# GpSimd builds the even one-hot row sets of j; tile 3's output product ahead of the latents' transposes; the expert search in three parts

## The diff under test

GpSimd gets `spread_j` for even q, called behind the issue of gather 35 + q/2, and DVE's `spread_i` loses its comparison for them; TensorE waits for `oj_pool` on even q. `project(3, 0, 16)` moves ahead of `normed(1, 2)` on TensorE. From group 3's search on, `top_experts` is called in three parts, in slots 3, 5 and 7 of the group before, and ACT's `gates` in slot 8 (group 2's gates too).

```diff
--- before.py
+++ after.py
@@ -1112,6 +1112,18 @@
                 else:
                     hold("v_acc", r + 1 - TOPK * (XH - 1))

+            def spread_j(q):
+
+                t = DENSE[1] if q < 32 else DENSE[0]
+                if q % 32 == 0:
+                    pool.wait_ge(*since("picked_t", 1 if q < 32 else 2))
+                if q >= 2:
+                    pool.wait_ge(sem("g_mm"), q - 1)
+                for k in range(4):
+                    c = JP + 4 * (q % 32) + k
+                    ins = nc.gpsimd.tensor_scalar(OJ[0][:, k, :], iota_keys, PICKT[t][:, c:c + 1], None, ALU.is_equal)
+                ins.then_inc(sem("oj_pool"), 1)
+
             pool.wait_ge(sem("o_tp"), T)
             pool.wait_ge(sem("gdn_out"), T)
             for g in range(2 * PH):
@@ -1123,6 +1135,9 @@
                     pool.indirect_dma_start(ROW[r % RN], None, uv_rows,
                                             bass.IndirectOffsetOnAxis(ap=EXPERT[g % 3][:, s:s + 1], axis=0)) \
                         .then_inc(sem(f"row{r % RN}"), 16)
+                    position = r - (RN - 1) - 2 * TOPK
+                    if 0 <= position < 2 * TOPK:
+                        spread_j(2 * position)

         @block.scalar
         def _(act):
@@ -1287,7 +1302,7 @@
                         spread_j(2 * (TOPK * (g - 2) + s) + 1)
                         g_copy(2 * (TOPK * (g - 2) + s))
                         g_copy(2 * (TOPK * (g - 2) + s) + 1)
-                    if s == 6 and g + 1 < 2 * PH:
+                    if s == 8 and g + 1 < 2 * PH:
                         gates(g + 1)
                     for n in pairs_at(TOPK * g + s):
                         pair(n)
@@ -1348,26 +1363,29 @@
                 v.scalar_tensor_tensor(out=N2[t], in0=shape(H[:, t, :]), scalar=n2r[:, t:t + 1], in1=shape(LN2B),
                                        op0=ALU.mult, op1=ALU.mult).then_inc(sem("n2"), 1)

-            def sixteen(t, h, besti, short=False):
+            def sixteen(t, h, besti, short=False, first=True, second=True):

                 sc = SCORES[t][:, 256 * h:256 * (h + 1)]
                 half = lambda ap, w: ap[:, NK * w:NK * (w + 1)]
                 s8 = lambda ap, w, r: ap[:, TOPK * w + 8 * r:TOPK * w + 8 * r + 8]
-                for w in range(2):
-                    v.max(s8(TOPS, w, 0), half(sc, w))
-                v.drain()
-                for w in range(2):
-                    v.match_replace(half(SC2, w), s8(TOPS, w, 0), half(sc, w), LOWEST)
-                for w in range(2):
-                    v.max_index(s8(TOPI, w, 0), s8(TOPS, w, 0), half(sc, w))
-                v.drain()
-                for w in range(2):
-                    v.max(s8(TOPS, w, 1), half(SC2, w))
-                v.drain()
-                for w in range(2):
-                    v.max_index(s8(TOPI, w, 1), s8(TOPS, w, 1), half(SC2, w))
+                if first:
+                    for w in range(2):
+                        v.max(s8(TOPS, w, 0), half(sc, w))
+                    v.drain()
+                    for w in range(2):
+                        v.match_replace(half(SC2, w), s8(TOPS, w, 0), half(sc, w), LOWEST)
+                    for w in range(2):
+                        v.max_index(s8(TOPI, w, 0), s8(TOPS, w, 0), half(sc, w))
+                    v.drain()
+                    for w in range(2):
+                        v.max(s8(TOPS, w, 1), half(SC2, w))
+                    v.drain()
+                    for w in range(2):
+                        v.max_index(s8(TOPI, w, 1), s8(TOPS, w, 1), half(SC2, w))
+                if not second:
+                    return
                 c3 = lambda ap: ap.rearrange("p (i j) -> p i j", i=TOPK)
                 if short:
                     v.tensor_scalar(CAND[:, 0:TOPK], TOPS[:, TOPK:2 * TOPK], TOPS[:, 0:1], None, ALU.add)
@@ -1387,16 +1405,28 @@
                 v.drain()
                 v.max_index(besti[:, 8:16], BEST[:, 8:16], cand2)

-            def top_experts(g):
-
-                par, t = g % 2, tile_of(g)
-                dve.wait_ge(sem("scores"), QUERIES.index(("c" if t == 0 else "d", g % PH)) + 1)
-                sixteen(t, g % PH, BESTI)
+            def top_experts(g, part=None):
+
+                t = tile_of(g)
+                if part in (None, 0):
+                    dve.wait_ge(sem("scores"), QUERIES.index(("c" if t == 0 else "d", g % PH)) + 1)
+                if part != 2:
+                    sixteen(t, g % PH, BESTI, first=part != 1, second=part != 0)
+                if part in (None, 1):
+                    gate_args(g)
+                if part in (None, 2):
+                    experts(g)
+
+            def gate_args(g):
+
+                par = g % 2
                 v.tensor_copy(TOPIF, TOPI)
                 if g >= 2:
                     dve.wait_ge(sem("weight"), TOPK * (g - 1))
                 v.tensor_scalar(GATE[par], BEST, BEST[:, 0:1], None, ALU.subtract).then_inc(sem("gate_arg"), 1)
                 v.drain()
+
+            def experts(g):

                 v.tensor_scalar(BESTIJ[:, 0:TOPK], BESTI, 4, None, ALU.logical_shift_right)
                 v.tensor_scalar(BESTIJ[:, TOPK:], BESTI, TOPK - 1, None, ALU.bitwise_and)
@@ -1485,9 +1515,6 @@
                     c = 4 * (q % 32) + k
                     ins = v.tensor_scalar(OI[q % 2][:, k, :], iota_keys, PICKT[t][:, IP + c:IP + c + 1],
                                           PICKT[t][:, GP + c:GP + c + 1], ALU.is_equal, ALU.mult)
-                if q % 2 == 0:
-                    c = JP + 4 * (q % 32)
-                    ins = v.tensor_tensor(OJ[0], over_rows(iota_keys, 4), over_cols(PICKT[t][:, c:c + 4], NK), ALU.is_equal)
                 ins.then_inc(sem("oi"), 1)

             def dot(g, s):
@@ -1577,8 +1604,10 @@
                     if (g, s) == (0, 3):
                         normed(1)
                         normed(2)
-                    if g and s == 4 and g + 1 < 2 * PH:
-                        top_experts(g + 1)
+                    if (g, s) == (1, 4):
+                        top_experts(2)
+                    if 2 <= g < 2 * PH - 1 and s in (3, 5, 7):
+                        top_experts(g + 1, s // 2 - 1)
                     if g == 1:
                         pick(*PICKS[s])
                         if s == 13:
@@ -1687,8 +1716,7 @@
             def g_tile(q):

                 pe.wait_ge(sem("oi"), q + 1)
-                if q % 2:
-                    pe.wait_ge(sem("oj"), (q + 1) // 2)
+                pe.wait_ge(sem("oj" if q % 2 else "oj_pool"), q // 2 + 1)
                 if q >= 2:
                     pe.wait_ge(sem("g_copy"), q - 1)
                 for k in range(4):
@@ -1753,13 +1781,13 @@
             score(1)
             project(1, 8, 16)
             project(2, 0, 16)
+            project(3, 0, 16)
             normed(1, 2)
             normed(2, 2)
             query(2)
             score(2)
             query(3)
             score(3)
-            project(3, 0, 16)
             pe.wait_ge(sem("h_sum"), 3)
             for g in range(1, GATES_BY):
                 for s in range(TOPK):
```

## The computation

```python
h = x + concat([o_mla, o_gdn]) @ w_out
n2 = rmsnorm(h, ln2_w)
q = (n2 @ w_q).reshape(T, 8, 2, 128)               # the latents
scores = einsum('thpd,hpnd->thpn', q, sub_keys)    # 128 keys i, 128 keys j
s_top, i_top = top_k(scores, 16)
cand = s_top[:, :, 0, :, None] + s_top[:, :, 1, None, :]
f_s, f_i = top_k(cand.reshape(T, 8, 256), 16)      # expert = 128 * i + j
gates = softmax(f_s)
hid = gelu(einsum('td,ted->te', n2, u_tab[experts]))
h = h + einsum('te,ted->td', gates * hid, v_tab[experts])
return rmsnorm(h, final_norm_w)
```

## Where the time went without the edit

| | |
|---|---|
| median of 3 runs | 1821.5 us (1818.39 to 1823.81) |
| profiled execution, its own time | 1812.81 us |
| its span in the profile | 1810.9 us |
| busy, share of the span | PE 91%, DVE 66%, ACT 28%, POOL 23% |
| the chain that ended last | PE 75%, DVE 14%, DMA 3% |
| load of the second query weights (`WQ[1]`) | 4096 KB |

### Its profile

One profiled execution on the slowest core, in us unless ns is written; L12 is line 12 of the kernel. 1 busy time (PEld: TensorE's weight loads), 2 busy tenths in 40 slices (PEclk: granted clock), 3 DMA queues, 4 the chain that ended last, 5 costly groups with the idle time before them and its releaser, 6 DMA issues.

```text
span 1810.9 us, 20351 instructions
## 1 busy us (share of the span) xinstructions
PE 1646.6 (91%) x6986; PEld 1124.9 (62%) x6986; DVE 1187.9 (66%) x2718; ACT 504.6 (28%) x1217; POOL 424.3 (23%) x400
## 2 busy tenths in 40 slices
PE   6999799998869996786789999999999999999994
PEld 3444577788536775654666666666666666666651
DVE  4633443533478899868986667767666676666766
ACT  3214122222132232587842111112111121211212
POOL 0000735535013111111223221222222222222221
PEclk9999899999989998899899999999999999999997
DMA  9000000004148443378589999999999999999996
GB/s 336 1 1 1 1 1 1 1 1 158 64 164 343 184 147 116 119 277 348 188 326 391 376 417 374 380 403 378 401 377 380 412 372 401 382 361 409 386 357 268
DMA packets 80551, 452.74 MB, mean 250 GB/s; under 512 B 7360, under 2 KB 12736, under 8 KB 38976
## 3 DMA queue, kind: packets, MB, share of 16 engines
q0 software_dynamic: 36992, 268.46, 37.9%
q1 hardware_dynamic: 43456, 182.98, 25.8%
HBM read 440.92 MB, written 10.49 MB: 249 GB/s over the span
## 4 chain that ended last, share of the span: by engine, by line
PE 75%; DVE 14%; DMA 3%; issue 3%; ACT 2%; POOL 2%; DVEq 1%; ACTq 0%; SPq 0%; POOLq 0%
PE PS L1717 23%; PE PS L1731 23%; PE PS L764 5%; PE PS L909 3%; PE PS L1660 3%; PE PS L917 2%; DMA R<-in_uv_rows,SMALL 2%; PE PS L1702 2%; PE PS L921 2%; PE PS L1632 2%; DVE R L1497 2%; PE PS L1695 2%; PE PS L790 2%; DVE H L1523 1%; PE PS L774 1%
## 5 line engine op out<-in xcount | busy, mean ns | idle before, releaser
L1123 POOL DMA_INDIRECT R<-in_uv_rows,SMALL x256 | 280.8, 1097 | 1063.6 <-DVE H L1523 763.7
L1717 PE MATMUL PS<-MIXT,R 128*128 128x256 f32 x2048 | 458.3, 381 | 0.0
L1731 PE MATMUL PS<-R,R1B 128*128 128x512 f32 x1024 | 451.0, 594 | 5.7 <-DMA R<-in_peer_v 5.7
L1717 PEld LDWEIGHTS PS<-MIXT,R 128*128 128x128 f32 x2048 | 389.7, 191 | 77.6 <-issue 28.7
L1731 PEld LDWEIGHTS PS<-R,R1B 128*128 128x128 f32 x1024 | 195.2, 191 | 226.3 <-issue 216.4
L1523 DVE SCALAR_TENSOR_TENSOR H<-R,SMALL,H 128x1024 f32<-128x1024 f32 x224 | 286.7, 1280 | 4.2 <-ACT SMALL L1130 4.1
L1177 ACT ACTIVATE SMALL<-SMALL 128x1 f32<-128x1 f32 x256 | 52.0, 203 | 770.2 <-DVE SMALL L1497 770.0
L1497 DVE CUSTOM_DVE_ANT_1 R<-R,MIXT 128x1024 f32<-128x1024 f32 x128 | 156.6, 1223 | 115.2 <-DMA R<-in_uv_rows,SMALL 115.1
L1497 DVE CUSTOM_DVE_ANT_0 R<-R,R1B 128x1024 f32<-128x1024 f32 x128 | 156.2, 1221 | 92.1 <-DMA R<-in_uv_rows,SMALL 90.6
L1695 PE MATMUL PS<-R 128*128 128x128 f32 x512 | 75.2, 297 | 48.5 <-DVE R L1490 36.8
L1695 PEld LDWEIGHTS PS<-R 128*128 128x128 f32 x512 | 68.2, 205 | 66.6 <-DVE R L1490 42.5
(11 more groups left out here) (272 smaller groups left out, 1954.4 us busy)
## 6 DMA issues: line engine op xcount, KB each, us to landing
R<-in_u_keys SPq DMA_DIRECT2D x64, 1024.0 KB, 9.5
R<-in_peer_v SPq DMA_DIRECT2D x64, 1024.0 KB, 10.4
R1A<-in_peer_wq SPq DMA_DIRECT2D x2, 4096.0 KB, 23.8
g_spill<-R1A SPq DMA_DIRECT2D x2, 4096.0 KB, 17.8
CONST<-g_spill SPq DMA_DIRECT2D x16, 512.0 KB, 11.9
R1A<-in_w_in SPq DMA_DIRECT2D x4, 1152.0 KB, 10.2
R1A<-in_w_out SPq DMA_DIRECT2D x2, 2048.0 KB, 10.1
R<-in_uv_rows,SMALL POOLq DMA_INDIRECT x256, 9.1
```

The costliest lines, as they stand in the source:

```text
L1123: pool.indirect_dma_start(ROW[r % RN], None, uv_rows, bass.IndirectOffsetOnAxis(ap=EXPERT[g % 3][:, s:s + 1], axis=0)) \
L1717: ins = mm(PS[:, 4 + n % 4, 2 * P * i:2 * P * (i + 1)], u[:, i, k, :], N2TD[:, k, :], start=k == 0, stop=k == KD - 1)
L1731: ins = mm(PS[:, 2 * c + half, :], w[:, i, c, :], vd[:, i, 512 * half:512 * half + 512], start=False, stop=n == PAIRS - 1 and i == 1)
```

## On the chip

New time over old: 1.036, so slower.

| | before | after |
|---|---|---|
| median | 1820.0 us (4 runs, 1818.39 to 1823.81) | 1887.8 us (4 runs, 1881.2 to 1889.62) |
| span of the profiled execution | 1810.9 us | 1886.0 us |
| mean granted TensorE clock | 0.965 | 0.944 |
| from the first `g_tile` to the end of the last | 728.7 to 922.5 us | 738.0 to 999.5 us |

The ratio is 1.036 (95% interval 1.034 to 1.039): 68 us slower. The two profiled executions lie further apart, 75 us, because the one before took 1812.8 us, 7 less than its median, and the one after 1887.9.

What follows compares the result with a forecast made beforehand. No engine alone was full in the stage building the dense gate matrix, whose changes reach the end; +12 (loop) - 6 (split search) - 5 (group 3) + 5 (tile 3's product) = +6 us, 1827.5 us, between 1809 and 1844.

Steps and rivals of the forecast that it cites:

- The loop: Group 2: GpSimd's row set 2p waits through gather 35+p for v_sum of row 31+p; one turn 6.1 us against 5.06.
- The four comparisons: GpSimd in each turn of group 2: four 128x128 operations at 0.4 us each, with 0.1 us for the signal.
- `g_tile` and `v_sum`, counted at 0.9 and 1.75 us: TensorE's members of one turn in group 2, after gather and comparisons: 0.9 us and 1.75 us of the 6.1 us.
- Nine ordinary slots lose 1 us each: Group 2: about nine ordinary slots lose 1 us each to the turn; with the decode slot's 3 us, 12 us.
- The slot with the decode: Group 2: this slot loses 3 us more, counted within the 12 us of the loop.
- 5 us back in group 3: Group 3, where DVE sets the pace: removing DVE's comparisons gives 5 us back.
- The product of tile 3: Ahead of the latents' transposes: second query weights load while DVE waits for gathered rows; 3 to 8 us, less 1: +5 us.
- The split search: Six slots over which the top-expert search is spread cost near 42 us where they took 48: 6 us back.

## Looking back

### Why the prediction was wrong

The main cause of the 68 us is a loop through the program order of two engines. GpSimd made the row set for `g_tile(2p)` (the product of one-hot rows for step 2p) only behind the issue of a gather that waits for the `v_sum` of slot p - 1 (TensorE's addition of that slot's gathered v rows), and TensorE runs the `v_sum` of slot p behind `g_tile(2p)`. With the same comparisons called one gather earlier the kernel took 1812.8 us instead of 1887.8: 75 us hang on that order alone. GpSimd's row sets alone, put into the kernel before, cost 64 us of the 68.

- **The loop.** The prediction named it, with its members in the right order. That step held: the gather starts 0.8 us after `v_sum` and takes 1.0 us, close to the 0.8 and 0.94 of the sum.
- **The four comparisons, estimated at 1.7 us with the signal.** They took 3.24 us. The estimate, 0.4 us each, came from a tensor_tensor of the same size on GpSimd that took 0.455 us; the tensor_scalar has a median of 0.63 us (shortest 0.59), and with DVE's dot product beside it a set takes 3.24 us, where four times 0.6 is 2.4.
- **`g_tile` and `v_sum`, counted at 0.9 and 1.75 us.** The rows of the kernel before had 1.13 and 1.98 us for them; in the turn they took 1.13 and 1.72, so a turn at full clock is 0.8 + 1.0 + 3.24 + 0.1 + 1.13 + 1.72 = 8.0 us, against 6.1 forecast. Then the clock fell: in turns in which TensorE was idle for 4.3 us it ran partly at 1.2 GHz (granted clock 0.67), `g_tile` took 2.05 and `v_sum` 3.1 us, and the turn 10.3 us. This term was not in the sum at all. With two of the four comparisons left out some turns still took 9.5 us, at 0.64, but four that had taken 39.6 us at 0.78 took 27.5 us at 1.00, and only 4.6 of those 12 us were comparisons. What exactly lowers the clock is not isolated here: one turn of the changed kernel had 1.00 with TensorE busy for 4.7 of 8.2 us.
- **"Nine ordinary slots lose 1 us each", 12 us in group 2, less 6 for the split search.** This is the step that failed. With turns of 8.0 to 10.8 us all slots of the group were set by the loop, also those over which the search is spread. The slot with the decode took 13.7 us, where 7.5 had been and 3 more were forecast: beside DVE's 128x2048 operations the four comparisons took 7.22 us. Group 2 took 152.3 us instead of 100.4: 52 us more, not 6.
- **"5 us back in group 3".** It lost 16 us (109.2 for 93.4). There the gather waits for DVE's `acc` (its addition of v), not for `v_sum`, and the comparisons come behind it too; TensorE ran two `g_tile`s in a row at the lower clock, 3.75 us for the pair. The prediction had worked out no turn for group 3. With the call one gather earlier the group took 88.8 us, so the order cost it 20 us. But the 5 us were not the comparisons' to give: with the search split alone, and DVE's comparisons in place, the group took 88.9 us.
- **The product of tile 3, +5 us.** It held: alone it made the kernel 4 us slower (1.002, 1.000 to 1.004, an interval that only just leaves out no change). The weights' load moved from 577 to 542 us, and DVE's waits for gathered rows went from 6.6 to 13.1 us.
- **The split search, -6 us.** Alone it gave 8 us (1811.0 us). In the changed kernel the stage took 261.5 us with it and 265.2 without it, so about 4 us seem to be left of it; the medians can't tell these from nothing.

The direction was right, the amount was not: 6 us forecast, 68 measured, outside the range of 1809 to 1844. The range had been set around the terms of the sum, with no case in which a longer turn makes its own members slower.

### What to carry to other kernels

When work moves to an engine that also issues transfers, write down the turn: what the issue ahead of it waits for, and whether that event stands behind the moved work's consumer in another engine's order. If the turn closes within one slot and is longer than the slot, every microsecond of it is paid in every slot, and one place earlier in the order can take it away (here 75 us for one number). Price each member of such a turn by its own instruction and by the clock that TensorE will have while it waits, and not by its duration in a full stage.

### What the runs showed of the hardware

- A tensor_scalar on 128x128 float32 with a compare took 0.59 us at least on GpSimd, while DVE's own on that shape took 0.28 us (four in 1.11 us); and a GpSimd tensor_tensor on that shape, with two inputs, took 0.455 us. The one-input operation was not the cheaper one. The page "GPSIMD Engine Reference" of the Trainium skill, in "4.1 Engine selection", has one-input operations as "roughly line-rate"; on this size, compared with DVE, the measurement decides, about half of DVE's rate.
- GpSimd's comparisons stretch when DVE's dot product, which reads two inputs from SBUF, runs beside them: this row of the kernel after holds the first two comparisons, and the dot product took 1.21 us within them.

```profile
815.53 2.07 POOL L1124 TENSOR_SCALAR R<-CONST,SMALL 128x128 f32<-128x128 f32 x2
```

  Two comparisons take 1.2 us undisturbed, so 0.87 us was lost beside that one instruction. In its table of specifications ("1. Specifications") the page "GPSIMD Engine Reference" of the Trainium skill names contention on the shared SBUF interface with DVE instructions that have two SBUF inputs; the trace agrees. In the first turn of group 2 a longer such instruction followed the dot product, and one comparison took 3.60 us:

```profile
745.04 3.60 POOL L1124 TENSOR_SCALAR R<-CONST,SMALL 128x128 f32<-128x128 f32 x1
...
745.97 2.28 DVE L1478 TENSOR_TENSOR R<-R,CONST 128x2048 f32<-128x2048 f32 x1
```

  Beside DVE's own tensor_scalars of 128x128 (one tensor read) four comparisons took 2.43 us, no longer than alone. No experiment changed DVE's instruction on purpose, so this is read from overlaps.
- The granted clock was 1.00 over a turn in which TensorE was busy 7.8 of 8.0 us, 0.67 over one with 6.0 of 10.3 us busy, and 1.00 again over one with 4.7 of 8.2 us busy. A stage that comes to wait can pay twice: the same four turns took 39.6 us at 0.78, and 27.5 us at 1.00 once 1.16 us of work had gone from each.
